# First weight load held for token tile 1 instead of 3, and the first block's products ahead of two transposes

### What does this kernel compute?

```python
def spatial_gating_mixer(x, w_in, b_in, v_g, v_b, w_s, b_s, w_out, b_out):
    h = jax.nn.gelu(x @ w_in + b_in, approximate=False)          # (B,S,2*D_GATE)
    u, v = h[..., :D_GATE], h[..., D_GATE:]
    v = layer_norm(v, v_g, v_b)
    ...
    v = jnp.einsum('gts,bnsgc->bntgc', w, v) + b_s.T[None, None, :, :, None]
    y = u * v.reshape(bsz, seq, D_GATE)
    return y @ w_out + b_out

def squared_relu_mlp(x, w1, w2):
    return jnp.square(jax.nn.relu(x @ w1)) @ w2

def reference(x, ...):
    for i in range(DEPTH):
        mix = spatial_gating_mixer(x, ...) if i % 2 == 0 else short_conv_mixer(x, ...)
        x = layer_norm(alpha * x + mix, ln_g[i, 0], ln_b[i, 0])
        x = layer_norm(alpha * x + squared_relu_mlp(x, mlp_w1[i], mlp_w2[i]),
                       ln_g[i, 1], ln_b[i, 1])
    return x
```

### What does the change do?

GpSimd's first weight loads wait for token tile 1 instead of tile 3. The loads of token tiles 6 and 7 wait for the fourth weight block instead of the fifth. The transposes of tiles 4 and 5, and the copies of their results, move behind part 0 of the first block; the ten products that nothing reads behind each of those two transposes go.

```diff
@@ TensorE, first_blocks
                     part(i, 0, 0, 512)
                     if i == 0:
+                        transpose(0, 0, 4)
+                        transpose(0, 0, 5)
                         e.wait_ge(S("xT"), at("xT", (0, 0, 5, 1)))
                     part(i, "a", 512, 256)
@@ TensorE, opening
-            for tt in range(6):
+            for tt in range(4):
                 transpose(0, 0, tt, tuple(range(7)))
                 idle_products(10)
@@ ScalarE, layer_a
                         gelu_part(i, 0, 0, 512)
+                        if i == 0:
+                            move_xT(0, 0, 4)
+                            move_xT(0, 0, 5)
                         gelu_part(i, "a", 512, 256)
@@ GpSimd, layer_a
                 if h == 0:
-                    e.wait_ge(S("x3"), at("x3", (0, 0)))
+                    e.wait_ge(S("x1"), at("x1", (0, 0)))
                     load_smalls("u", 0, 0, 7)
@@ SyncE, opening
                 if tt == 6:
-                    e.wait_ge(S("ws4"), at("ws4", 4))
+                    e.wait_ge(S("ws3"), at("ws3", 3))
                 load_x(0, 0, tt)
```

### What does the profiler show before the change?

The page is one execution under the profiler, slowest core; times in us unless marked ns, Lnnn a source line. Parts: engine busy times, 40 slices in busy tenths (PEclk is TensorE's granted clock), DMA queues, the critical chain, the costliest instruction groups (busy, mean ns, idle before and its releaser), DMA issues.

```text
span 1500.7 us, 21595 instructions; the slowest of 8 cores (1492.8 to 1500.7 us)
## 1 busy us (share of the span) xinstructions
PE 1478.1 (98%) x7364; PEld 697.4 (46%) x7364; DVE 713.4 (48%) x1280; ACT 438.1 (29%) x771; POOL 261.7 (17%) x406
## 2 busy tenths in 40 slices
PE   7999999999999999999999999999999999999998
PEld 5545454444444444444444444444444444544443
DVE  1135853233775773234720467331357667522457
ACT  3455343013122252022034543410321234410310
POOL 2126413002011002011000562120110200210100
PEclk9999999999999999999999999999999999999999
DMA  9965569915858349659654654982475863891402
GB/s 178 180 107 114 123 114 137 162 22 90 142 103 137 57 90 158 104 97 135 147 119 71 106 130 67 126 128 56 63 116 96 136 109 50 135 166 30 64 28 85
DMA packets 112810, 160.61 MB, mean 107 GB/s; under 512 B 65328, under 2 KB 65328, under 8 KB 112576
## 3 DMA queue, kind: packets, MB, share of 16 engines
q0 software_dynamic: 45328, 115.63, 49.0%
q1 hardware_dynamic: 65216, 35.73, 11.9%
q10 hardware_dynamic: 2160, 7.87, 1.3%
HBM read 251.73 MB, written 10.49 MB: 175 GB/s over the span
## 4 chain that ended last, share of the span: by engine, by line
PE 88%; DVE 4%; DMA 4%; issue 3%; ACT 1%; POOL 0%; DVEq 0%; SPq 0%; ACTq 0%; POOLq 0%
PE ps L478 29%; PE ps L432 27%; PE ps L283 15%; PE ps L391 7%; PE ps L419 6%; DMA xres<-x 2%; DMA wsm<-wsm 2%; PE ps L501 1%; DVE xres L761 1%; PE ps L321 1%; PE ps L347 1%; DVE t L902 0%; PE ps L328 0%; DVE xres L775 0%; DMA xT<-xb 0%
## 5 line engine op out<-in xcount | busy, mean ns | idle before, releaser
L432 PE MATMUL ps<-xT,wsm 128*128 128x512 bf16 (+1 forms) x2144 | 444.4, 369 | 3.4 <-DVE xres L764 0.9
L478 PE MATMUL ps<-wbig,H 128*128 128x512 bf16 x2016 | 436.4, 379 | 0.0
L432 PEld LDWEIGHTS ps<-xT,wsm 128*128 128x128 bf16 x2144 | 209.1, 98 | 237.8 <-issue 7.0
L478 PEld LDWEIGHTS ps<-wbig,H 128*128 128x128 bf16 x2016 | 197.3, 98 | 237.9
L629 ACT ACTIVATE t<-ps 128x512 f32<-128x512 f32 (+1 forms) x268 | 154.1, 578 | 479.7 <-PE ps L432 477.1
L965 DVE TENSOR_TENSOR H<-t 128x512 bf16<-128x512 f32 (+1 forms) x254 | 167.8, 666 | 256.5 <-ACT t L629 256.3
L1059 POOL DMA_DIRECT2D wsm<-wsm x188 | 100.1, 537 | 907.9 <-PE ps L432 521.7
L283 PE MATMUL ps<-xT,wsm 128*128 128x512 bf16 x592 | 133.3, 379 | 0.0
L764 DVE SCALAR_TENSOR_TENSOR xres<-xres,ps 128x512 f32<-128x512 f32 x68 | 46.7, 687 | 179.2 <-PE ps L478 174.0
L283 PE MATMUL ps<-xT,wbig 128*128 128x512 bf16 x544 | 122.8, 379 | 0.0
L391 PE MATMUL ps<-wbig,xT 128*128 128x512 bf16 x512 | 118.3, 379 | 0.0
(11 more groups left out here) (95 smaller groups left out, 920.7 us busy)
## 6 DMA issues: line engine op xcount, KB each, us to landing
wbig<-wbig POOLq DMA_DIRECT2D x120, 512.0 KB, 15.3
wsm<-wsm POOLq DMA_DIRECT2D x188, 256.0 KB, 7.6
xres<-x SPq DMA_DIRECT2D x22, 512.0 KB, 10.2
lnc<-rows SPq DMA_DIRECT2D x17, 512.0 KB, 7.2
out<-scrB ACTq DMA_DIRECT2D x15, 512.0 KB, 2.7
xh<-x POOLq DMA_DIRECT2D x8, 256.0 KB, 19.1
wbig<-wsm POOLq DMA_DIRECT2D x4, 256.0 KB, 19.4
xT<-xb SPq DMA_TRANSPOSE x48, 3.1
```

What stands on the lines that cost most here:

```text
L432: ins = e.matmul(ps[:, 0:n], w[kc], xT[:, kc, c0:c0 + n], start=(kc == 0), stop=(kc == 7))
L478: ins = e.matmul(ps[:], H[:, kc, tt * 128:(tt + 1) * 128], wbig[slot][:, kc, :], start=(kc == 0), stop=(kc == 15))
```

### How long did it take before?

| | us |
|---|---|
| time, median of 3 runs | 1640.89 |
| lowest and highest run | 1498.21, 1696.23 |
| the profiled execution's own time | 1502.34 |
| its span (slowest core) | 1500.7 |
| spans of the eight cores | 1492.8 to 1500.7 |
| TensorE busy in the span | 1478.1 (98%) |
| VectorE busy in the span | 713.4 (48%) |
| ScalarE busy in the span | 438.1 (29%) |

### What did the forecast say?

It took TensorE to be bound in the opening by arrivals of token tiles and weights. First-block gain of 0.5 to 1 us plus most of 3.2 us of waits made 2 to 4 us, likeliest 3: 1495.4 us, range 1490 to 1503.

### Did it help?

The edit hardly moved the run time (+0.19%).

The changed kernel is slower by 0.19%: the ratio of its time to that of before is 1.0019, with a 95% interval of 1.0013 to 1.0026. Its median is 1501.82 us over 18 runs, that of the kernel before 1499.02 us, also over 18 runs. (Some executions of either kernel run with a lower granted clock on one die and take up to 1805 us; the ratio leaves them out, and two of the first three runs of before were such.)

A forecast was written before the change was run, and what follows sets the result against it.

The forecast's parts named there:

- the first weight would land near 18 us: Ahead of the first block: its weight, issued some 2.6 us earlier, should land near 18 us; that block started at 20.57 us.
- tile 5 would come near 19.5 to 20.5 us: Token tile 5, cast at 16.98 us before, still in flight beside the weights and expected near 19.5 to 20.5 us.
- what part 0 didn't fill of the wait for it would be the whole cost of the moved transposes: First block: its first 512 columns fill about 1.8 us of the wait for tile 5; the rest falls on the moved transposes.
- 0.5 to 1 us would so be kept at the end of the first block: End of the first block: of the 2.6 us by which the weight is issued earlier, 0.5 to 1 us stays gained.
- the waits of 1.66 and 1.51 us for tiles 6 and 7 would vanish: TensorE's waits for the last two token tiles: loads issued about 2.2 us earlier, most of 3.2 us together should vanish.
- The rival that was named: Opening: weights take DMA share from tiles 2 to 5, tile 5 after 22 us, later weights wait; TensorE loses 3 us, 1501 us.

### Why was the prediction wrong?

It forecast 1495.4 us, 2 to 4 us less than the lowest time of before (1498.2 us; the likeliest gain of 3 us would give 1495.2 us). Over 18 runs each, the median went from 1499.02 to 1501.82 us, 2.8 us slower. The time lies in the range only because that was wide, 1490 to 1503 us; the direction was wrong.

The main cause is the new order: the transposes of token tiles 4 and 5, and their copies, behind the first block's first 512 columns (part 0) instead of ahead of them. With the order changed alone, and the loads held back as before, the kernel was 0.25% slower; with the loads released earlier and the order left alone it showed no difference (ratio 0.9996, 0.9987 to 1.0005). The order lengthens the stretch from the first block's first product to the first product for tiles 6 and 7 (part "b"), medians of eight cores, from 24.30 us without waits to 29.00 us:

| term | us | how it is read |
|---|---|---|
| half clock in the first products | 1.56 | 29.00 to 27.44 with the gaps filled by products that nothing reads |
| wait for ScalarE's copies of tiles 4 and 5 | 1.74 | 27.44 to 25.70 with the next block's products in that wait |
| the moved transposes themselves, and a remainder | 1.40 | 25.70 to 24.30 with the earlier loads alone; the transposes take 0.89 of it (19.59 to 20.48 us on core 5), and 0.37 is wait for the copies that stays |

Against these 4.7 us stand 1.57 us from the earlier first block and 0.36 us by which the kernel before takes longer than 24.30 us (24.66 us). The balance is 2.8 us, the measured loss. Point by point:

- That the first weight would land near 18 us, as it was to be issued 2.6 us earlier: the number was right, by luck. The first block starts at 17.1 to 18.3 us on the eight cores. But the loads were issued 3.9 us earlier at the median (9.4 instead of 13.3 us), and the block starts only 1.57 us earlier. All eight cores wait for this weight, 7.9 to 9.8 us from its issue to the first product; with the order alone changed, and the weights issued later, they wait for it too, and it is 5.4 to 6.3 us. These two kernels differ in the loads' issue alone: issued early, the weights share the DMA engines with tiles that are still in flight (DMA share 0.99 in 10 to 16 us on core 3 of the changed kernel, 0.86 on core 7 of the kernel before). The Trainium skill, "DMA: Bandwidth & Descriptors", section "Queues, rings and completion order", says that a DMA engine takes turns between its queues by packets. The longer landing agrees with that, though no run took the token loads away to show it by itself.
- That tile 5 would come near 19.5 to 20.5 us, that what part 0 didn't fill of the wait for it would be the whole cost of the moved transposes, and that 0.5 to 1 us would so be kept at the end of the first block: the step that failed. Tile 5's cast began at 15.7 to 17.7 us, 0.34 us later than before at the median, and the moved transposes never waited for a token tile. Nothing was kept: ScalarE's activation that follows the first block's last product starts at 24.64 us instead of 22.11 us, 2.5 us later (medians of eight cores). In the kernel before, the transposes and their copies ran ahead of the first block, while the weight was still on its way; on core 7, whose first block starts at 20.57 us:

```profile
17.93 0.61 PE L276 MATMUL ps<-ident,xb 128*128 128x128 bf16 x8
...
18.41 1.09 ACT L545 ACTIVATE xT<-ps 128x512 bf16<-128x512 f32 x2 [0.20 <-PE ps L276]
```

Behind part 0 they stand on the path, and ScalarE's copies with them. The prediction put both at nothing; the transposes take 0.89 us at full clock, and the copies make a wait of 1.4 to 2.1 us on every core.

- The granted clock wasn't in the prediction at all. With two transposes and twenty products less in front, TensorE idles 1.7 to 4.2 us ahead of the first block (0 to 2.2 us in the kernel before), and all eight cores fall to 0.50 there or in part "a". The Trainium skill, "TensorE: Matmul & The Clock Gate", section "HAM oscillation — how this bites in real kernels", describes this: a wait for DMA between groups of products lets the gate close, and the next group starts cold. The trace of core 0 agrees: 4.17 us of idle time, then eight products in 3.57 us, where core 5 took 1.89 us. The products that nothing reads weren't waste: 40 more of them ahead of the first block, and 30 in the wait for the copies, brought the clock back to 1.00 on all cores. No run took away the twenty alone, so what they do without the two transposes is not shown.
- That the waits of 1.66 and 1.51 us for tiles 6 and 7 would vanish: they did, on all cores. Their loads were issued 4.7 us earlier at the median (22.0 instead of 26.7 us), not 2.2 us. But this larger term of the sum, most of 3.2 us, was mis-sized: only the slowest core of the profiled execution of before had both waits. Of the other seven, between the first product and part "b", one waited 0.35 us for tile 7, one 0.65 us for ScalarE to free a bank of PSUM, one 1.48 us for a weight, and four not at all. At the median of the cores the stretch is only 0.36 us longer than without waits, and with the earlier loads alone, which also remove them, no gain in time is resolved. The term was read from the one core that the page shows.
- The rival that was named, tile 5 after 22 us and later weights late, gave nearly the right time (1501 us) by luck, for a reason that did not occur.

### What carries over to other kernels?

Work that hides in another wait is free where it stands; before it is moved behind the work that the wait holds up, its whole chain has to be costed there, the copies on the other engine included, and what the emptied wait does to the clock. Here that made 4.7 us against 1.57 us gained. If such a move is wanted, independent products belong between the transposes and the wait for their copies: with the next block's products there, and filler ahead of the first block, the products for the last two token tiles (part "b") started at 43.96 us instead of 46.68 us. That only brought the kernel back to its time before the change (ratio 1.0007, 0.9998 to 1.0016), not below it. And a wait that the page shows on the slowest core should be looked up on the other cores before it is counted as a gain.

### What did the runs show of the hardware that wasn't expected?

TensorE's clock fell after rather short idle times, and not always at once. On core 1 of the changed kernel TensorE idled 1.72 us and then did part 0 at full clock; the granted clock fell only after the transposes and a second wait, of 2.09 us, and stood at 0.50 in the stretch from 24 to 26 us. In the kernel before, core 4 idled 2.17 us ahead of the first block and kept 1.00 from 10 to 30 us; one stretch of it (us, PE busy, granted clock, DMA share, GB/s):

```profile
18.00:20.00 2.00, 0.00 (x0) 1.00 0.97 145
```

One execution of the kernel with the earlier loads alone has both: ahead of the transposes of tile 4, core 3 idled 2.00 us and kept 1.00, while core 6 idled 1.99 us and was at 0.50 from 18 to 19 us. The length of one wait therefore doesn't tell whether the clock falls. What else decides is not shown here.
